# Recurrent layers: picks and picked attention moved among the projections, output projection in two parts; norms summed with one token per partition

**Trace summary.** How to read it: one execution, slowest core, us unless ns; L and a number is a source line. 1 busy time by engine, 2 the same in 40 slices (tenths; PEclk the granted TensorE clock), 3 DMA queues, 4 the chain that set the end, 5 groups by cost and what they waited for, 6 DMA issues and landing times.

```text
span 3406.4 us, 50180 instructions
## 1 busy us (share of the span) xinstructions
PE 3224.1 (95%) x20684; PEld 2692.3 (79%) x20684; DVE 1687.3 (50%) x2364; ACT 1194.0 (35%) x1803; POOL 62.6 (2%) x27
## 2 busy tenths in 40 slices
PE   6999989998999989999999999999889999997998
PEld 4777856653888878887666999998779999886898
DVE  2223348674332343333355556653756656358465
ACT  4222243462322242223235434432244443232443
POOL 0000012000000000000000000000100000001000
PEclk8999989999999999999999999999899999998999
DMA  6544312472222222222211554543124545330353
GB/s 279 199 153 168 137 61 74 154 292 74 90 96 99 99 74 99 99 94 88 94 70 38 191 182 163 184 148 124 39 87 181 183 166 178 127 119 2 136 186 112
DMA packets 60727, 437.99 MB, mean 129 GB/s; under 512 B 6752, under 2 KB 8032, under 8 KB 8160
## 3 DMA queue, kind: packets, MB, share of 16 engines
q1 hardware_dynamic: 59216, 424.70, 34.2%
q0 software_dynamic: 576, 7.26, 0.5%
q10 hardware_dynamic: 720, 2.91, 0.2%
HBM read 433.78 MB, written 1.05 MB: 128 GB/s over the span
## 4 chain that ended last, share of the span: by engine, by line
PE 84%; DVE 8%; ACT 4%; DMA 2%; issue 1%; DVEq 0%; SPq 0%; ACTq 0%
PE bankA L546 29%; PE bankV L546 28%; PE bankA L479 13%; PE bankV L479 4%; PE bankA L385 2%; DMA ring<-in_stream 2%; DVE arena L933 1%; PE bankA L1072 1%; PE bankV L1035 1%; ACT arena L333 1%; PE bankV L1779 1%; PE bankA L1061 1%; ACT w_hi L410 1%; ACT h_hi L340 1%; DVE arena L937 1%
## 5 line engine op out<-in xcount | busy, mean ns | idle before, releaser
L416 DVE TENSOR_TENSOR w_lo<-ring,w_hi 128x2048 fp32r<-128x2048 f32 x264 | 605.1, 2292 | 866.5 <-ACT w_hi L410 865.6
L410 ACT ACTIVATE w_hi<-ring 128x2048 fp32r<-128x2048 f32 x264 | 504.1, 1909 | 649.5 <-PE bankA L546 528.9
L546 PE MATMUL bankA<-h_hi,w_lo 128*128 128x256 f32 (+2 forms) x1408 | 463.4, 329 | 45.7 <-DVE h_lo L458 30.8
L546 PE MATMUL bankV<-h_hi,w_lo 128*128 128x256 f32 (+2 forms) x1408 | 456.5, 324 | 4.9 <-DVE w_lo L416 4.9
L546 PE MATMUL bankA<-h_lo,w_hi 128*128 128x256 f32 (+2 forms) x1408 | 459.2, 326 | 0.0
L546 PE MATMUL bankA<-h_hi,w_hi 128*128 128x256 f32 (+2 forms) x1408 | 458.9, 326 | 0.0
L546 PE MATMUL bankV<-h_hi,w_hi 128*128 128x256 f32 (+2 forms) x1408 | 454.3, 323 | 0.0
L546 PE MATMUL bankV<-h_lo,w_hi 128*128 128x256 f32 (+2 forms) x1408 | 454.3, 323 | 0.0
L546 PEld LDWEIGHTS bankA<-h_hi,w_lo 128*128 128x128 f32 (+1 forms) x1408 | 270.2, 192 | 78.4 <-issue 37.2
L479 PE MATMUL bankA<-hT,ring 128*128 128x256 f32 (+2 forms) x1168 | 304.1, 421 | 13.2 <-ACT hT L333 6.7
L479 PEld LDWEIGHTS bankA<-hT,ring 128*128 128x128 f32 (+1 forms) x1168 | 223.8, 193 | 89.8 <-issue 55.4
(11 more groups left out here) (288 smaller groups left out, 4343.2 us busy)
## 6 DMA issues: line engine op xcount, KB each, us to landing
ring<-in_stream SPq DMA_DIRECT2D x404, 1024.0 KB, 4.8
shared<-in_tab POOLq DMA_DIRECT2D x1, 2144.0 KB, 11.2
xT<-in_xT ACTq DMA_DIRECT2D x1, 2048.0 KB, 16.8
arena<-in_bias POOLq DMA_DIRECT2D x1, 2048.0 KB, 8.7
pk<-in_pack POOLq DMA_DIRECT2D x1, 1613.0 KB, 11.1
shared<-in_tab POOLq DMA_DIRECT2D x1, 1280.0 KB, 14.3
out<-hT SPq DMA_DIRECT2D x1, 1024.0 KB, 4.5
const<-in_const ACTq DMA_DIRECT2D x1, 513.0 KB, 5.4
```

Of the source, the lines that this page charges most:

```text
L410: act.eng.activation(w_hi[:, sp % 2, :], ring[:, c % WEIGHT_SLOTS, :], ACT.Copy).then_inc(hi_made, 1)
L416: v.eng.tensor_tensor(w_lo[:, sp % 2, :], ring[:, c % WEIGHT_SLOTS, :], w_hi[:, sp % 2, :].bitcast(F32), ALU.subtract).then_inc(used[c % W ...
L546: ins = pe.eng.matmul(out, l[wc], r, start=start and q == 0, stop=stop and q == 2)
```

**Timings so far.**

| | us |
|---|---|
| Time, median of 3 (lowest, highest) | 3409.1 (3404.51, 3411.43) |
| The profiled execution's own time | 3408.24 |
| Its span in the profile | 3406.4 |
| PE busy | 3224.1 (95%) |
| PE weight loads busy | 2692.3 (79%) |
| DVE busy | 1687.3 (50%) |
| ACT busy | 1194.0 (35%) |
| PE share of the chain that ended last | 84% |
| DVE share of that chain | 8% |

**Reference program.**

```python
def second_block(x, ...):
    for l in range(DEPTH):                                   # DEPTH = 2
        x = x + 0.5 * swiglu_2(rmsnorm(x, ffn1_norm[l]), ...)
        h = rmsnorm(x, mix_norm[l])
        # projections of h: recurrence slab, picked attention slab, retention slab
        o_a = rwkv7_mixer(...)                               # a scan over 256 tokens
        o_b = dsa_mixer(q_b, c_b, iq_b, ik_b, iw_b, ...)     # picked attention
        o_c = retention_mixer(...)
        x = x + jnp.concatenate([o_a, o_b, o_c], axis=-1) @ w_out[l]
        x = x + 0.5 * swiglu_2(rmsnorm(x, ffn2_norm[l]), ...)
    return rmsnorm(x, final_norm)

def rmsnorm(x, g, eps=1e-6):
    return x * lax.rsqrt(jnp.mean(x * x, axis=-1, keepdims=True) + eps) * g

def dsa_mixer(q, c_kv, iq, ik, iw, kv_norm, w_uk, w_uv):     # 6 heads; 8 index heads; topk = 64
    c = rmsnorm(c_kv, kv_norm)
    q_lat = jnp.einsum('bthd,hdc->bthc', qh, w_uk) * HEAD_DIM ** -0.5
    rel = jax.nn.relu(jnp.einsum('bqhd,bsd->bqhs', iq_b, ik))
    score = jnp.einsum('bqh,bqhs->bqs', iw_b, rel)           # masked to keys not behind the query
    _, idx = lax.top_k(score, topk)                          # the picks
    logits = jnp.einsum('bqhc,bqkc->bqhk', q_lat_b, c_sel)   # over the picked keys alone
    o_lat = jnp.einsum('bqhk,bqkc->bqhc', jax.nn.softmax(logits), c_sel)
    return jnp.einsum('bqhc,hcd->bqhd', o_lat, w_uv)
```

**Change tried.**

- Index scores and picks: index projections are streamed first, the 16 index scores stand between projection tiles, and the picks follow before VectorE's shift of the recurrent slab (the lerp).
- The picked attention is cut in 16 steps that stand between the later projections, the rotation and the retention.
- The output projection takes the products of five feature tiles (attention, retention) first for all eight output tiles, in eight banks, and those of the scan's three afterwards.
- The norms' squares are the stationary operand and a column of ones the moving one, so that a token's sum lies on its own partition; root and reciprocal work on one column for each 128 tokens, and a matmul with the identity spreads the factor, which VectorE reads from PSUM.

```diff
-AHEAD = [*range(10), TQ, TQ + 1, TK, TK + 1, TG, SIK]
-BEHIND = [SQ + 2, SC, SQ, SQ + 1, *range(SIQ, SIQ + 4)]
+ORDER = [*range(SIQ, SIQ + 4), SIK, SC, *range(10), SQ, SQ + 1, SQ + 2, TQ, TQ + 1, TK, TK + 1, TG]
...
-                ins = stream.mm(pe, bank[:, 0:n], ones[128], squares[:, k, 0:n], k == 0, k == KD - 1)
+                for q in range(n // P):
+                    ins = stream.mm(pe, bank[:, q:q + 1], squares[:, k, q * P:(q + 1) * P], ones[128][:, 0:1],
+                                    k + q == 0, k == KD - 1 and q == n // P - 1)
+            ins.then_inc(full["V"][j % 4], 1)
+            j = pe.take("V")
+            pe.wait_ge(freed["V"][j % 4], pe.opens(j))
+            pe.wait_ge(rsum_made, pe.next(rsum_made))
+            for q in range(n // P):
+                ins = pe.eng.matmul(banks["V"][j % 4][:, q * P:(q + 1) * P], bass.broadcast_tensor_aps(rsum[:, q:q + 1], ones[128])[0],
+                                    cat["ident"], start=True, stop=True)
...
-            act_root(act, act.take("V"), rsum[:, 0:n], D, par("eps"))
+            act_root(act, act.take("V"), rsum[:, 0:n // P], D, par("eps"))
+            act.job["V"] += 1
...
         def vec_rsum(v, n):
 
             j = v.take("V")
             v.wait_ge(freed["V"][j % 4], v.frees(j))
-            v.eng.reciprocal(rsum[:, 0:n], rsum[:, 0:n]).then_inc(v_self, 1)
-            v.wait_ge(v_self, v.next(v_self))
-
-        def vec_spread(v, n, affine, gain, split):
-
+            v.eng.reciprocal(rsum[:, 0:n // P], rsum[:, 0:n // P]).then_inc(rsum_made, 1)
+            return v.take("V")
+
+        def vec_spread(v, n, spread, affine, gain, split):
+
+            v.wait_ge(full["V"][spread % 4], v.fills(spread))
+            factor = banks["V"][spread % 4][:, 0:n]
             for k in range(KD + 2 * bool(split)):
                 if k < KD:
                     out = silb[:, k % 4, 0:n] if split else hT[:, k, 0:n]
                     if affine:
-                        ins = v.eng.tensor_tensor(out, xT[:, k, 0:n], rsum[:, 0:n], ALU.mult)
+                        ins = v.eng.tensor_tensor(out, xT[:, k, 0:n], factor, ALU.mult)
                     else:
-                        ins = v.eng.scalar_tensor_tensor(out, xT[:, k, 0:n], par(gain, k), rsum[:, 0:n], ALU.mult, ALU.mult)
-                    if affine or split:
+                        ins = v.eng.scalar_tensor_tensor(out, xT[:, k, 0:n], par(gain, k), factor, ALU.mult, ALU.mult)
+                    if k == KD - 1:
+                        ins.then_inc(freed["V"][spread % 4], 1)
+                        v.wait_ge(freed["V"][spread % 4], v.frees(spread))
...
+        UNITS = 12
+        PICK_STEPS = UNITS + LAG + 1
+
+        def pe_pick(pe, l, i):
+
+            if i < UNITS:
+                h, qt = divmod(i, 2)
+                j = pe.take("V")
+                plan[f"score{l}", i] = j
+                pe.wait_ge(freed["V"][j % 4], pe.opens(j))
+                bank = banks["V"][j % 4]
+                pe.eng.matmul(bank[:, 0:T], qlat[:, h, P * qt:P * qt + P], fs[:, SC, :], start=True, stop=False)
+                pe.eng.matmul(bank[:, 0:T], cat["eights"], acc[:, qt, :], start=False, stop=True).then_inc(full["V"][j % 4], 1)
+            u = i - LAG
+            if 0 <= u < UNITS:
+                j = pe.take("A")
+                plan[f"turned{l}", u] = j
+                pe.wait_ge(freed["A"][j % 4], pe.opens(j))
+                pe.wait_ge(pick_normed, pe.next(pick_normed))
+                for c in range(2):
+                    ins = pe.eng.transpose(banks["A"][j % 4][:, c * P:(c + 1) * P], pn2[u % DEEP][:, c * P:(c + 1) * P], cat["ident"])
+                ins.then_inc(full["A"][j % 4], 1)
+            u -= 1
+            if u >= 0 and u % 2:
+                j = plan[f"turned{l}", u]
+                pe.wait_ge(freed["A"][j % 4], pe.frees(j))
+                j = pe.take("A")
+                pe.wait_ge(freed["A"][j % 4], pe.opens(j))
+                for c in range(2):
+                    ins = pe.eng.matmul(banks["A"][j % 4][:, 0:T], ctok[:, c, :], pT2[:, u // 2 % 2, c, :], start=c == 0, stop=c == 1)
+                ins.then_inc(full["A"][j % 4], 1)
+
+        def act_pick(act, l, i):
+
+            if i < UNITS:
+                j = plan[f"score{l}", i]
+                b = i % DEEP
+                act.wait_ge(pick_max, act.next(pick_max))
+                act.eng.activation(scores2[:, b, :], banks["V"][j % 4][:, 0:T], ACT.Exp, bias=st2[:, b, 0:1], scale=0.125,
+                                   accum_out=st2[:, b, 2:3]).then_inc(freed["V"][j % 4], 1)
+                act.wait_ge(freed["V"][j % 4], act.frees(j))
+                act.eng.sem_inc(pick_summed, 1)
...
+        def vec_unit(v, l, i):
+
+            if i < UNITS:
+                j = plan[f"score{l}", i]
+                nm = st2[:, i % DEEP, 0:1]
+                v.wait_ge(full["V"][j % 4], v.fills(j))
+                v.eng.tensor_reduce(nm, banks["V"][j % 4][:, 0:T], AX.X, ALU.max, negate=True).then_inc(v_self, 1)
+                v.wait_ge(v_self, v.next(v_self))
+                v.eng.tensor_scalar(nm, nm, 0.125, None, ALU.mult).then_inc(v_self, 1)
+                v.wait_ge(v_self, v.next(v_self))
+                v.eng.sem_inc(pick_max, 1)
+            u = i - DEEP + 1
+            if 0 <= u < UNITS:
+                b = u % DEEP
+                v.wait_ge(pick_summed, v.next(pick_summed))
+                v.eng.reciprocal(st2[:, b, 5:6], st2[:, b, 2:3]).then_inc(v_self, 1)
+                v.wait_ge(v_self, v.next(v_self))
+                if u >= DEEP:
+                    j = plan[f"turned{l}", u - DEEP]
+                    v.wait_ge(full["A"][j % 4], v.fills(j))
+                v.eng.tensor_scalar(pn2[b], scores2[:, b, :], st2[:, b, 5:6], None, ALU.mult).then_inc(v_self, 1)
+                v.wait_ge(v_self, v.next(v_self))
+                v.eng.sem_inc(pick_normed, 1)
...
+            plan[f"index{l}"], plan[f"read{l}"] = [], []
+            w = by_k(stream.next(pe))
+            pe_tiles(pe, w, KD, [(0, P, T), (P, 24, T)], lambda k, n: hT[:, k, 0:n], True)
+            for tt in range(2):
+                rows(w, P + 16, 8, tt)
+            tiles(3)
+            j = pe.job["A"] - 1
+            w = by_k(stream.next(pe))
+            tile(w, 0)
+            pe.wait_ge(freed["A"][j % 4], pe.frees(j))
+            index(0, 4)
+            j = pe.take("V")
+            plan[f"latent{l}"] = j
+            pe.wait_ge(freed["V"][j % 4], pe.opens(j))
+            pe.wait_ge(a_pe, pe.next(a_pe))
+            pe.eng.matmul(banks["V"][j % 4][:, 0:T], ones[128], sqr[:, 2, :], start=True, stop=True).then_inc(full["V"][j % 4], 1)
+            tile(w, 1)
+            index(4, 4)
+            w = by_k(stream.next(pe))
+            tile(w, 0)
+            index(8, 4)
+            tile(w, 1)
+            index(12, 4)
+            tiles(3)
+            plan[f"lerp{l}"] = pe.job["A"] - 1
+            tiles(2)
...
             pe.wait_ge(v_pe, pe.next(v_pe))
             pe_sums(pe, w1)
...
+            uk, uv = par(f"uk_{l}", 0, 384), par(f"uv_{l}", 0, 384)
+            for h in range(6):
+                j = pe.take("A")
+                pe.wait_ge(freed["A"][j % 4], pe.opens(j))
+                pe.eng.matmul(banks["A"][j % 4][:, 0:T], uk[half(h), P * (h // 2):P * (h // 2) + P], fs[half(h), SQ + h // 2, :],
+                              start=True, stop=True).then_inc(full["A"][j % 4], 1)
+            w = by_k(stream.next(pe))
+            tile(w, 0)
+            pe.wait_ge(freed["A"][j % 4], pe.frees(j))
+            pe_pick(pe, l, 0)
+            tile(w, 1)
+            pe_pick(pe, l, 1)
+            w = by_k(stream.next(pe))
+            tile(w, 0)
+            turned_in = pe.job["A"] - 1
+            pe_pick(pe, l, 2)
+            tile(w, 1)
+            pe_pick(pe, l, 3)
+            plan[f"rots{l}"] = pe.job["V"]
...
-            tiles(1)
+            pe_pick(pe, l, 4)
+            w = by_k(stream.next(pe))
+            rows(w, 0, CH, 0)
...
+            for i in (9, 10, 11):
+                pe_pick(pe, l, i)
             plan[f"norms{l}"] = pe.job["V"]
-            pe.wait_ge(a_pe, pe.next(a_pe, 2))
...
+            plan[f"scan{l}"] = pe.job["V"]
             pe.wait_ge(v_pe, pe.next(v_pe))
             pe_sums(pe, w1)
+            for i in range(12, PICK_STEPS):
+                pe_pick(pe, l, i)
+            j = pe.job["A"] - 1
+            pe.wait_ge(freed["A"][j % 4], pe.frees(j))
+            for t in range(3):
...
+            means = [pe.take("V") for _ in range(3)]
+            squared = [pe.take("V") for _ in range(3)]
+            plan[f"means{l}"], plan[f"variance{l}"] = means[0], squared[0]
+
+            pe.stage()
+
+            def sums(jobs, src):
+                for t, j in enumerate(jobs):
+                    pe.wait_ge(freed["V"][j % 4], pe.opens(j))
+                    pe.eng.matmul(banks["V"][j % 4][:, 0:T], ones[64], src[:, t, :], start=True, stop=True).then_inc(full["V"][j % 4], 1)
+
```

(125 more changed lines are left out.)

290 lines of the change are left out of this document (119 added, 171 removed).

**Predicted.** Projections bound by TensorE, scan and attention by VectorE and waits between engines. Ideal 27 us a layer, net 17 after waits and half clock, 34 in all, plus 10 from norms: 3365 us, between 3338 and 3392.

**After the run.** The kernel now needs 1.1% more time.

The changed kernel takes 3447.6 us (median of 4 runs, 3443.5 to 3448.9) beside 3408.7 us of the kernel before on the same chip: ratio 1.0112, interval 1.0099 to 1.0125. It is 38.9 us slower. The prediction said 3365 us.

What follows compares the result with a forecast made beforehand.

Steps and rivals of the forecast that it cites:

- 34 us from the recurrent layers: Two recurrent layers, picks and attention moved among the projections: ideal saving 27 us a layer, net 17, 34 in all.
- 10 us from the norms: Nine norms: a reciprocal of 1.75 us saved at 256 tokens, twice that at 512; about 1 us net a norm.
- sums with one moving column are bound by weight loads: 0.17 us an instruction: Norms' sums on TensorE: 10.9/64 = 0.17 us an instruction, with twice or four times as many instructions.
- 6 us a layer for in-order waits and 4 for half clock: Given back: waits in VectorE's chain behind the lerp, about 6 us; half clock behind the scan, some 4 us.
- the 3 left for the index sums and the state norm: Recurrent layers: three index sums go; the state norm's reciprocals go under the output projection's first part; no separate saving given.
- The output projection in two parts hides the chain of the state norm: State norm, three reciprocals of 1.75 us and some 6 us around them, goes under 80 matmuls, 17 us.
- The picks leave the scan, and 10 us a layer of them stood on the chain.: Picks move from the scan, about 10 us on the chain, into 46.6 us of VectorE waiting for the projections.
- The attention saves 14 us a layer: Attention behind the scan fills 32 us at half clock; among the projections it costs TensorE 18, saving about 14.
- The strongest way to the other side: Softmax-unit waits, half clock among the projections and norms' weight loads outrunning reciprocal savings give 3435 us; chance of slower 0.05.

**Why the prediction was wrong.**

The prediction was 3365 us, 44 us less than before, from two terms: 34 us from the recurrent layers and 10 us from the norms. It came out 39 us slower, 83 us from the forecast. With the norms of before put back, the recurrent layers are off by 51 of these (17 us slower instead of 34 faster) and the norms by 32 (22 us slower instead of 10 faster).

**The main cause of the measured outcome is the clock of TensorE in the norms' sums of single columns.** In the new norm the squares are the weights and one column of ones moves through them. With that one column replaced by 128 equal ones (the root reads the first of each 128 sums), and nothing else changed, the kernel took 3411.3 us instead of 3447.6, the same as before (ratio 1.0004, interval 0.9995 to 1.0014), and its time at half clock fell from 273 to 190 us, the value of the kernel before. The 83 us at half clock can cost at most half of that, 41 us, and 36 were measured. With the single columns TensorE issued without a pause, and still the granted clock was 0.55 in the norm ahead of the second recurrent layer (0.95 before, 1.00 with 128 columns), and it stayed at half level for the first 5.8 us of the projections behind. The recurrent layers' loss of 17 us is there too, but the new norms, once the clock holds, give 15 us back, so that the net loss is about that of the clock. The Trainium skill, page "TensorE: Matmul & The Clock Gate", section "What's actually happening", says: "the default state is throttled, and activity releases the throttle." The trace agrees in so far as the clock is lower where TensorE does less (0.59 in a stretch behind the scan where it was busy for 17.7 of 25.2 us); but here it also fell in a norm's sums where TensorE was busy for 9.24 us of 9.60, with one column in each matmul, at a mean clock of 0.73. Why the clock fell with one column is not shown by these runs; that it fell with them, and stood at 1.00 with 128 in the same norm (832.3 to 840.0 us of that run), is.

**The norms (forecast 10 us faster).** The step that failed is "sums with one moving column are bound by weight loads: 0.17 us an instruction". At 2.4 GHz the cost is even lower than I had it, 0.12 us each (32 instructions in 3.84 us with 128 columns). But the step took the cost of an instruction as all that it costs: what those instructions do to the clock was put at nothing, and it measured 36 us. The rest of the term was right: at 256 tokens the reciprocal went from 1.75 to 0.17 us, and the spread costs 0.68 us at full clock. With 128 columns the new norms are 14.7 us faster than the old ones in the same kernel (3411.3 against 3426.0 us); as the change has them they are 21.6 us slower (3447.6 against 3426.0). The largest single loss stands at the start, 9.7 us up to the first feed-forward. TensorE now waits there for the reciprocal ahead of the second part of the modulation, and I had blamed that; but with 128 columns, and that wait still in, only 1.4 us of it were left.

**The recurrent layers (forecast 34 us faster).** With the norms of before in the changed kernel, they were 16.6 us slower (3426.0 against 3409.3). The step that failed is what the forecast gave back for the moved work: 6 us a layer for in-order waits and 4 for half clock. The savings came in as a whole: with the output projection repaired as well, the stretch from the levels to the output projection became 42 us shorter in each layer, where the forecast took off 32 for the attention, 10 for the picks and 3 more. But the projections became 48.5 and 43.7 us longer, where the forecast had 18 us of moved attention and 6 of waits. The forecast's own sum is also short of a source: of its 27 us a layer, 14 are the attention's and 10 the picks', and the 3 left for the index sums and the state norm are not worked out. Step by step:

- *The output projection in two parts hides the chain of the state norm: no loss foreseen.* It hides the chain, but the first part over all eight tiles holds all four slots of the weight ring, so the next feed-forward's first weights come late and TensorE waits 4.5 us and then runs at half clock. With six tiles in the first part the kernel was 14.6 us faster (3433.0 us), and the profile shows 5.5 us of it at this place in each layer. No term of the sum had this.
- *The picks leave the scan, and 10 us a layer of them stood on the chain.* The term was about twice too large, if not more. The kernel before with no picks at all took 11.6 us less, 5.8 a layer, and in its profile only 1.5 and 1.9 us a layer left the chain. In the step of the scan that was looked at, TensorE was working beside the pick for 0.9 us on the matmuls for which VectorE would have waited in any case. And the picks came back as work elsewhere: VectorE's 46.6 us of idle time ahead of the lerp is 2.0 us now.
- *The attention saves 14 us a layer, since it costs TensorE 18 of its 32 us wherever it stands; in-order waits give 6 back.* The stretch behind the scan did shrink, by 37 us. But the projections grew by 43.7 us in the second layer, with the norms and the output repaired. By the spacing of matmuls at full clock (0.216 us with 256 columns, 0.12 us with 128) I estimate that about 21 us of that is work that moved; the other 23 are waits (11.6 us with TensorE idle, 0.5 before), half clock (0.93 on average, 0.95 before) and a remainder that no run splits. The waits alone were twice the 6 us. With VectorE's last two softmax steps moved ahead of two 1.75 us reciprocals that stood between, 11 us came back (3407.9 against 3418.9 us), so in-order waits do hold a good part of it; with that, and the norms of before, the moved work breaks even with the kernel before.

**The strongest way to the other side** was named: the engines wait for each other at each softmax unit, the clock halves and the norms' weight loads outrun the reciprocals; 3435 us. The measured time lay 13 us behind it. The first part occurred (six waits for the softmax units, 12.7 us in total), and of the second a little (a mean clock of 0.90 in the second layer's projections, 0.95 before). The third did not occur as it was meant: with the clock held up by 128 columns, the new norms with all their weight loads are faster than the old. The clock in the norms, which carried the net loss, was in none of the parts, so that the number came near by luck. It was given a chance of 0.05.

**What doesn't quite add up.** The parts as measured one by one differ with what stands beside them: the six tiles gave 14.6 us with the new norms and 7.1 us with the old. Single runs of one kernel differ by up to 13 us (14 runs of the kernel before, 3402.8 to 3415.6), so the parts are good to a few microseconds each.

**What to carry to other kernels.**

Count a matmul with one moving column not only by its spacing at full clock: look at the granted clock during it and behind it, and compare the mean granted clock of both kernels early: here 0.961 against 0.972 pointed at 36 of the 39 us. It doesn't show everything: with the norms of before the clock was 0.970 and the kernel still 17 us slower. Where weights stream through a ring, a stage that keeps several chunks open delays the first chunk of the stage behind it; count the slots. And an instruction on the chain of waits is worth its duration only if the engine that it releases had nothing else to do: look at what runs beside it before taking it off. Work that is moved into a full stretch is not free there either: count its own time and the waits that its order brings.

**What the runs showed of the hardware.**

In the norm ahead of the second recurrent layer the sums with one column, 32 instructions without a pause, took 0.19 us each where those with 128 columns took 0.12 us; with the same weight loads the wider matmuls were the faster ones, since TensorE was at 1.2 GHz for most of the narrow ones and at 2.4 GHz for the wide ones. The same 128x128 spread took 1.19 us for four instructions behind the narrow sums and 0.68 us behind the wide ones. Ahead of the narrow sums stood a feed-forward in which TensorE had run without a gap at full clock (34.5 of 34.5 us at 1.00), so the clock fell during the sums themselves: the first 8 spacings from start to start are about 0.11 us and the last 22 are 0.213 us. In the norm ahead of the first recurrent layer of the changed kernel it is otherwise, by windows (the sums, then the spread and the first products behind them):

```profile
2293.00:2297.20 4.20, 4.07 (x35) 3.84 (x33) 0.84 (x2) 2.01 (x3) 0.00 (x0) 0.95 0.00 0
2297.20:2303.00 5.80, 4.55 (x12) 3.70 (x13) 3.39 (x9) 0.17 (x1) 0.00 (x0) 0.50 0.00 0
```

There the same sums kept nearly full clock and took 3.5 us, as they do with 128 columns, and the drop came behind them. So the same instructions lost the clock at a different place; what decides the place is not shown.
